# First chunk of a state-space layer: skip term on TensorE, gelu from PSUM, weighed inputs in PSUM, factors made half a turn ahead

## Chip, cores and metric

One Trainium2 chip; the program runs on 8 cores, each with 2 of the 16 prompts and 16 of the 128 decode sequences. The time is that of the slowest core in device microseconds, lower is better; the kernel before is timed by the median of three runs.

## The reference, cut to what matters

```python
def s5_mixer(u, h0, a, log_dt, b, c, d_skip, w_glu):   # 64 groups of 16 channels, a 64-dim complex state each
    ab, bb = s5_discretize(a, log_dt, b)
    bu = einsum('blgc,gnc->blgn', u, bb)
    x = associative_scan(ab, bu)
    y = real(einsum('blgn,gcn->blgc', x, c))
    y = y.reshape(bsz, length, D_MODEL) + d_skip * u        # the skip term
    z = gelu(y) @ w_glu
    gate_in, gate = split(z, 2)
    return gate_in * sigmoid(gate)

# layer 0: x = x + s5_mixer(rmsnorm(x)); x = x + relu(rmsnorm(x) @ w_up)**2 @ w_down
# layer 1: sliding-window attention over a shared K/V, then the same kind of MLP
```

## The kernel before

A core's 4,096 prompt rows are cut into 4 chunks for the state-space layer and 8 units of 512 rows for everything behind it. In a chunk, block `g` covers 8 of the 64 groups in two halves `h`: it turns the inputs (`ut`), makes and weighs them by cosines and sines (`x`), scans (`scan`), weighs the states (`m`), multiplies them out (`y`), adds the skip term `du` and applies gelu (`ge`), and turns the result for the gate matmuls (`tg`). Chunk 0 (blocks 0 to 7) runs before any large matmul; between its steps `tables` builds the factors of the blocks to come (`ml`, `w1`, `w2`, `w3`), which are also stored for the later chunks, and the decode sequences' own steps (`sx`, `sy`) and the casts of the weights to bf16 are interleaved. Chunks 1 to 3 (blocks 8 to 31) run between the large matmuls. `plan` writes one list of steps that every engine goes through in order, and `place` gives each step its PSUM bank.

Of the kernel before, what the change touches and what calls it, by code (L numbers as in the profile page):

```python
# [7 lines left out]
F32 = mybir.dt.float32  # L8
# [8 lines left out]
NG = 64  # L17
# [92 lines left out]
class Mem:  # L110
# [91 lines left out]
    def lay_out(self):  # L202
# [75 lines left out]
        self.ssqs = sb("ssqs", [64, 1], F32)  # L278
        self.srstd = sb("srstd", [64, 1], F32)
        self.sXT = self.nc.alloc_sbuf_tensor_at("sXT_l0", [128, 8, 64], BF16, offset=self.sb_base + dead_a2)  # L280
        self.ssg = self.nc.alloc_sbuf_tensor_at("ssg_l0", [64, 256], F32, offset=self.sb_base + dead_mask)
# [147 lines left out]
class Program:  # L429
# [11 lines left out]
    def sp_setup(self, e, w):  # L441
# [15 lines left out]
        for r in range(8):  # L457
            for s in range(2):
                e.dma_start(out=m.x0[r][s * 64:(s + 1) * 64], in_=self.x_rows(0, s, r)).then_inc(*S["x0_loaded%d" % (r // 2)].dma(r // 2))
        e.dma_start(out=m.Dv[:], in_=m.ssm_d[0].partition_broadcast(128)).then_inc(*S["skip_loaded"].dma("all"))  # L460
        for dst, src in ((m.Dg, m.ssm_d[0]), (m.Dgain, m.norm_mix[0])):
# [221 lines left out]
    def dve_dv(self, e, w):  # L683
        m, S = self.m, self.S
        w.wait_ge(*S["skip_loaded"].at("all"))
        e.tensor_tensor(out=m.Dv[:], in0=m.Dv[:], in1=m.gB[:], op=ALU.mult).then_inc(*S["dve_setup"].up("skip"))

# [30 lines left out]
    def plan(self):  # L718
# [27 lines left out]
        P.extend([("w1", 0, 0), ("w2", 0, 0), ("td", 0), ("w3", 0, 0), ("xn", 0, 0), ("xn", 0, 1), ("w1", 0, 1), ("w2", 0, 1), ("ml", 1, 0), ("w3", 0, 1), ("cast",), ("cast",), ("xn", 0, 2), ("xn", 0, 3)])  # L746
        P.extend([("w1", 1, 0), ("w2", 1, 0), ("ml", 1, 1), ("ta", 0), ("w3", 1, 0), ("td", 1), ("cast",), ("cast",), ("dv",)] + [("xn", 0, r) for r in range(4, 8)] + [("tst", 0), ("tsa", 0), ("w1", 1, 1), ("w2", 1, 1), ("w3", 1, 1), ("tsa", 1), ("cast",), ("cast",)])
        P.extend([("sh0", 0), ("sh0", 1), ("shw", 0), ("shw", 1), ("sbp",), ("sut",), ("du", 0)])
        for g in range(8):
# [177 lines left out]
    def tables(self, g):  # L927

        a = g + 2
        A = [[("ml", a, 0), ("w1", a, 0)], [("w2", a, 0)], [("ml", a, 1), ("w1", a, 1), ("w3", a, 0)], [("w2", a, 1), ("w3", a, 1), ("tsa", a)]]  # L930
        if a > 7:
            A = [[]] * 4
        B = ([("ta", g + 1)] + ([("td", g + 2)] if g < 2 else []) + [("tst", g + 1)]) if g < 3 else []
        C = [("cast",)] if g < 6 else []
        return B + A[0] + A[1] + C + A[2] + C + A[3]
# [18 lines left out]
    def s5_block(self, g):  # L954

        first, last = g % 8 == 0, g % 8 == 7
        if g < 8:

            return [s for s in self.s5_steps(g, first, last) if s[0] not in ("tabe", "tabt", "tabw") and s != ("du", 0)]
        return self.s5_steps(g, first, last)  # L960
# [17 lines left out]
    def s5_tail(self, c):  # L978
        return [("cy", c), ("y", c * 8 + 7, 1), ("ge", c * 8 + 7)] + ([("st", c), ("sst", c)] if c == 3 else [])

# [23 lines left out]
    def place(self, P):  # L1004

        light = {"ut": "ut_out", "x": "x_weighed", "y": "y_summed", "tg": "tg_out", "cy": "carried", "st": "state_out",
                 "tx": "tx_out", "kt": "kt_out", "qt": "qt_out", "sc": "s_biased", "pv": "o_normed", "ot": "ot_out", "w1": "w1_out", "w2": "w2_out", "w3": "w3s_out"}
        light.update({"sut": "ut16_out", "sh0": "sh0_out", "shw": "sh_weighed", "sx": "sx_weighed", "sy": "sy_out", "sgt": "sgt_out", "sho": "sho_out", "sgl": "sgl_mult", "stx": "stx_out",
# [7 lines left out]
                     "skv": lambda: [("kvq", 7, 0)], "sq": lambda j: [("kvq", 7, 1 + j)], "so": lambda j: [("o", 7, j)]})  # L1016
        self.wtiles, self.closing_step = [], {}
        number, final = {}, {}
        for i, s in enumerate(P):
# [12 lines left out]
        for i, s in enumerate(P):  # L1032
# [4 lines left out]
            if k in light:  # L1037
# [9 lines left out]
                for b in banks:  # L1047
                    used[b] = i
                sig = (light[k], args)
            elif k in heavy:  # L1050
                sig = (heavy[k], args)
                if k == "up":
                    banks = [args[2] % 2]
                elif k == "down":
                    banks = [2 + args[4]]
                    sig = (heavy[k], args[:3] + args[4:])
                else:
                    banks = [2 + args[1] % 4]
# [190 lines left out]
    def pe_prompt(self, e, w):  # L1249
        do = {"vt": self.pe_vt, "sut": self.pe_sut, "sh0": self.pe_sh0, "shw": self.pe_shw, "sx": self.pe_sx, "sy": self.pe_sy, "sgt": self.pe_sgt, "sho": self.pe_sho, "sgl": self.pe_sgl, "stx": self.pe_stx,  # L1250
              "sup": self.pe_sup, "sdn": self.pe_sdn, "skv": self.pe_skv, "sq": self.pe_sq, "skt": self.pe_skt, "sqt": self.pe_sqt, "snw": self.pe_snw, "skk": self.pe_skk, "ssc": self.pe_ssc,
# [48 lines left out]
    def pe_w3(self, e, w, g, h, b, before):  # L1300
# [4 lines left out]
        e.matmul(m.banks[b][:, 0:512], lhsT=m.swapb[:], rhs=self.table("W3", g, h).rearrange("p g k -> p (g k)"), start=True, stop=True).then_inc(*S["w3_turned"].up((g, h)))  # L1305

    def pe_ut(self, e, w, g, b, before):
        m, S = self.m, self.S
        w.wait_ge(*S["x_normed"].at(g // 8 * 8 + 7))
        self.free(w, before)  # L1310
        bkb = m.banks[b][:].bitcast(BF16)
        for gl in range(8):
            ins = e.transpose(out=bkb[:, gl * 128:(gl + 1) * 128], in_=m.HNg[:, (g % 8) * 8 + gl].rearrange("p s c -> p (s c)"), identity=m.identb[:])
        ins.then_inc(*S["u_turned"].up(g))

    def pe_x(self, e, w, g, h, k, b, before):
# [7 lines left out]
        ins.then_inc(*S["x_made"].up((g, h, k)))  # L1324

    def pe_y(self, e, w, g, h, b, before):
        m, S = self.m, self.S
        w.wait_ge(*S["m_made"].at((g, h)))
        if g >= 8:
            w.wait_ge(*S["tw_loaded%d" % h].at(g))  # L1330
        else:
            w.wait_ge(*S["w3s_out"].at((g, h)))
            w.wait_ge(*S["w2_out"].at((g, h)))
        self.free(w, before)
        W2, W3, W3s = self.table("W2", g, h), self.table("W3", g, h), self.table("W3s", g, h)
        hm = m.Hm[h]
        for q in range(4):
            out = m.banks[b][:, q * 128:(q + 1) * 128]
            e.matmul(out, lhsT=hm[:, 0, q, :], rhs=W3[:, q, :], start=True, stop=False)
            e.matmul(out, lhsT=hm[:, 1, q, :], rhs=W3s[:, q, :], start=False, stop=False)  # L1340
            ins = e.matmul(out, lhsT=m.UT[g % 2][:, 4 * h + q, :], rhs=W2[:, q, :], start=False, stop=True)
        ins.then_inc(*S["y_made"].up((g, h)))
# [137 lines left out]
    def act_prompt(self, e, w):  # L1480
        do = {"rt": self.act_rt, "m": self.act_m, "sns": self.act_sns, "snu": self.act_snu, "vt": self.act_vt, "sbo": self.act_sbo, "sbp": self.act_sbp, "sut": self.act_sut, "sh0": self.act_sh0, "sy": self.act_sy, "sge": self.act_sge, "sho": self.act_sho, "sgl": self.act_sgl, "sn": self.act_sn,
              "sup": self.act_sup, "sqn": self.act_sqn, "skt": self.act_skt, "sqt": self.act_sqt, "snw": self.act_snw, "skk": self.act_skk, "ssc": self.act_ssc,
              "ta": self.act_ta, "w1": self.act_w1, "w2": self.act_w2, "w3": self.act_w3, "gains": self.act_gains, "xq": self.act_xq, "xn": self.act_xn, "ut": self.act_ut, "ge": self.act_ge, "tg": self.act_tg, "st": self.act_st,
              "ss": self.act_ss, "up": self.act_up, "glu": self.act_glu_step, "kvq": self.act_kvq, "kvn": self.act_kvn,
# [88 lines left out]
    def act_ut(self, e, w, g, b, before):  # L1573
# [4 lines left out]
        e.copy(out=m.UT[g % 2][:].rearrange("p g k -> p (g k)"), in_=m.banks[b][:].bitcast(BF16)[:, 0:1024]).then_inc(*S["ut_out"].up((g,)))  # L1578

    def act_ge(self, e, w, g):  # L1580
        m, S = self.m, self.S
# [60 lines left out]
    def act_glu_step(self, e, w, u, i, b, before, ns):  # L1642
# [8 lines left out]
        if u == 1 and i == 0:  # L1651
            w.wait_ge(*S["y_summed"].at((7, 1)))
        if i >= 4:
# [105 lines left out]
    def dve_x(self, e, w, g, h, k, b, before):  # L1759
# [4 lines left out]
        if k and (g or h):  # L1764
            w.wait_ge(*S["x_added" if g < 8 or (g == 8 and not h) else "x_summed"].at((g, 0) if h else (g - 1, 1)))
        e.tensor_tensor(out=m.tB[:] if k else m.tA[h][:, :, :, 2:66], in0=xv, in1=ins_b(self.table("S" if k else "C", g, h), 2, 2), op=ALU.mult).then_inc(*S["x_weighed"].up((g, h, k)))  # L1766
        if k and g < 8:
            xs = m.tA[h][:, :, :, 2:66]
            w.wait_ge(*S["x_weighed"].last())
            e.tensor_tensor(out=xs, in0=xs, in1=m.tB[:], op=ALU.add).then_inc(*S["x_added"].up((g, h)))  # L1770

# [25 lines left out]
    def dve_y(self, e, w, g, h, b, before):  # L1797
        m, S = self.m, self.S
        w.wait_ge(*S["y_made"].at((g, h)))
        w.wait_ge(*S["du_made"].at(g))  # L1800
# [209 lines left out]
    def pool_du(self, e, w, g):  # L2010
        m, S = self.m, self.S
        gsl = slice((g % 8) * 8, (g % 8 + 1) * 8)
        if g:
            w.wait_ge(*S["y_summed"].at((g - 1, 1)))
        else:
            w.wait_ge(*S["dve_setup"].at("skip"))
        w.wait_ge(*S["x_normed"].at(g // 8 * 8 + 7))
        e.tensor_tensor(out=m.du[:].rearrange("p t (g c) -> p g t c", g=8), in0=m.HNg[:, gsl, :, :],  # L2018
# [774 lines left out]
```

## Time and profile before

| | |
|---|---|
| time, median of three runs | 3059.41 us (3050.8 to 3438.86) |
| the profiled execution's own time | 3047.7 us |
| its span, slowest core (core 3) | 3046.1 us |
| spans of the 8 cores | 2998.7 to 3046.1 us |
| busy: PE, DVE, ACT, POOL | 92%, 41%, 36%, 34% |
| DVE busy in 100 to 250 us | 42.67, 42.41 and 45.79 us of each 50 |
| PE busy in 100 to 250 us | 33.76, 35.75 and 35.64 us of each 50 |
| PE busy in 250 to 300 us | 35.07 us of 50 |

PE is TensorE, PEld its weight loads, DVE VectorE, ACT ScalarE, POOL GpSimd, SP the engine that issues most DMA. PEclk is TensorE's granted clock as a share of full speed. Busy shares of the whole span are averages over stages with different limits, so a change in one stage is read from that stage: blocks 0 to 7 lie between about 96 and 250 us.

### The profile page before, as it was taken

How to read it: one execution, taken by the hardware profiler on the slowest of the kernel's cores; microseconds unless marked ns; L12 is line 12 of the kernel's file. 1: busy time of each engine (PE TensorE's matmuls, PEld its weight loads, DVE VectorE, ACT ScalarE, POOL GpSimd, SP SyncE). 2: the span in 40 equal slices, each digit the busy share in tenths (PEclk: the TensorE clock that was granted, in tenths of full speed). 3: DMA queues.
4: the chain of work that ended last, by engine and by line, in shares of the span. 5: the costliest groups of instructions: out<-in, count | busy, mean ns of one | idle time of the engine just before them, and what ended most of it. 6: DMA issues, size and time to landing. Idle time of an engine off the chain costs nothing.

```text
span 3046.1 us, 48825 instructions; the slowest of 8 cores (2998.7 to 3046.1 us)
## 1 busy us (share of the span) xinstructions
PE 2795.3 (92%) x16771; PEld 1411.7 (46%) x16771; DVE 1261.1 (41%) x2186; ACT 1110.4 (36%) x2108; POOL 1032.9 (34%) x1196
## 2 busy tenths in 40 slices
PE   4576899799999989999999899999999999999999
PEld 3564344344444445444444444444444444444453
DVE  6884355343333535220343444444334443543301
ACT  5433532433225222313252543526253434434120
POOL 3432554536345352515140321304040403215040
PEclk9687999999999999999999999999999999999899
DMA  8999688779598886846544435445354545355234
GB/s 167 160 140 196 160 229 234 203 229 240 165 239 211 238 225 197 220 155 198 191 166 165 167 139 177 155 144 191 139 189 144 187 145 185 126 166 132 97 126 142
DMA packets 153598, 539.10 MB, mean 177 GB/s; under 512 B 17580, under 2 KB 75340, under 8 KB 111180
## 3 DMA queue, kind: packets, MB, share of 16 engines
q1 hardware_dynamic: 101484, 490.61, 49.9%
q0 software_dynamic: 51152, 45.09, 12.9%
q8 instruction: 141, 2.31, 0.3%
q14 instruction: 101, 0.83, 0.1%
q10 hardware_dynamic: 720, 0.26, 0.0%
HBM read 531.65 MB, written 96.14 MB: 206 GB/s over the span
## 4 chain that ended last, share of the span: by engine, by line
PE 78%; DMA 9%; DVE 6%; issue 3%; ACT 2%; POOL 1%; SPq 1%; DVEq 0%; ACTq 0%; POOLq 0%
PE bank L1394 27%; PE bank L1384 25%; PE bank L1404 5%; PE bank L1415 5%; DMA W<-wup 4%; PE bank L1425 4%; DMA xst<-xp 2%; DMA trb<-sTr 2%; PE bank L1375 1%; PE bank L1453 1%; PE bank L2349 1%; PE bank L1465 1%; DMA Ya<-y 1%; DVE Gs L1786 1%; PE bank L1296 1%
## 5 line engine op out<-in xcount | busy, mean ns | idle before, releaser
L1384 PE MATMUL bank<-XT,W 128*128 128x512 bf16 x4096 | 946.3, 383 | 54.0 <-DMA W<-wup 26.7
L1394 PE MATMUL bank<-W,Hh 128*128 128x512 bf16 x4096 | 938.6, 382 | 1.5 <-DMA W<-wdn 1.5
L2031 POOL TENSOR_TENSOR Hh<-Hh 128x512 bf16<-128x512 bf16 x512 | 550.0, 1078 | 701.8 <-ACT Hh L1637 700.6
L1384 PEld LDWEIGHTS bank<-XT,W 128*128 128x128 bf16 x4096 | 386.0, 98 | 497.8 <-issue 93.7
L1394 PEld LDWEIGHTS bank<-W,Hh 128*128 128x128 bf16 x4096 | 389.5, 98 | 449.4 <-issue 29.6
L1637 ACT ACTIVATE Hh<-bank 128x512 bf16<-128x512 f32 x512 | 305.5, 598 | 618.4 <-PE bank L1384 615.6
L1905 DVE TENSOR_TENSOR scf<-bank,bias 128x512 f32<-128x512 f32 x248 | 160.5, 686 | 353.7 <-PE bank L1453 350.6
L1404 PE MATMUL bank<-W,XTg 128*128 128x512 bf16 x1024 | 230.6, 387 | 8.5 <-DVE du L1850 4.0
L1702 ACT ACTIVATE exb<-scf 128x512 bf16<-128x512 f32 x248 | 151.2, 626 | 232.2 <-DVE scf L1905 168.9
L1955 POOL TENSOR_SCALAR rstd<-ssq 128x1 f32<-128x1 f32 x96 | 25.7, 267 | 519.0 <-ACT HNt L1620 513.9
L1404 PEld LDWEIGHTS bank<-W,XTg 128*128 128x128 bf16 x1024 | 100.8, 99 | 135.4 <-issue 22.8
L1858 DVE TENSOR_TENSOR R<-bank,R 128x512 f32<-128x512 f32 x128 | 87.9, 689 | 154.7 <-PE bank L1394 154.7
L1850 DVE TENSOR_TENSOR HNt<-bank,HNt 128x256 f32<-128x256 f32 x112 | 47.0, 424 | 249.2 <-ACT HNt L1655 249.0
L2004 POOL TENSOR_TENSOR tA<-tA,tB 128x512 f32<-128x512 f32 x48 | 61.8, 1287 | 249.1 <-DVE tB L1766 249.1
L1786 DVE TENSOR_TENSOR_SCAN Gs<-tA,mhalf,RT 128x264 f32<-128x264 f32 x128 | 138.7, 1125 | 0.0
L1620 ACT ACTIVATE HNt<-R 128x1024 bf16<-128x1024 f32 x96 | 100.9, 1052 | 74.1 <-DVE R L1930 43.9
L1425 PE MATMUL bank<-W,OTt 128*128 128x512 bf16 x512 | 115.9, 385 | 10.8 <-ACT OTt L1711 10.8
L2026 POOL TENSOR_TENSOR R<-R,HNt 128x256 f32<-128x256 f32 x112 | 81.0, 728 | 115.9 <-DVE HNt L1850 94.4
L1415 PE MATMUL bank<-W,XTq 128*128 128x512 bf16 x512 | 112.3, 379 | 0.3 <-DVE Qb L1890 0.3
L1828 DVE TENSOR_SCALAR HNt<-R,rstd 128x1024 bf16<-128x1024 f32 x96 | 86.1, 906 | 61.4 <-POOL rstd L1957 61.4
L2018 POOL TENSOR_TENSOR du<-HN,Dv 128x1024 f32<-128x1024 bf16 x32 | 74.6, 2331 | 105.1 <-DVE yt L1806 105.1
L1766 DVE TENSOR_TENSOR tA<-bank,trb 128x512 f32<-128x512 f32 x48 | 33.0, 687 | 182.1 <-DMA trb<-sTr 163.9
(376 smaller groups left out, 3037.5 us busy)
## 6 DMA issues: line engine op xcount, KB each, us to landing
W<-wup SPq DMA_DIRECT2D x128, 1024.0 KB, 6.8
W<-wdn SPq DMA_DIRECT2D x128, 1024.0 KB, 5.3
W<-wglu SPq DMA_DIRECT2D x28, 1024.0 KB, 7.3
W<-wkvq SPq DMA_DIRECT2D x24, 1024.0 KB, 5.0
wyb<-sWy SPq DMA_DIRECT2D x48, 384.0 KB, 10.4
wup<-w_up POOLq DMA_DIRECT2D x16, 1024.0 KB, 48.0
wdn<-w_down POOLq DMA_DIRECT2D x16, 1024.0 KB, 62.7
R<-xp SPq DMA_DIRECT2D x8, 2048.0 KB, 22.0
```

Of the source, the lines that this page charges most:

```text
L1384: ins = e.matmul(m.banks[b][:, 0:512], lhsT=W[:, kt, (ft % 4) * 128:(ft % 4 + 1) * 128], rhs=m.XT[:, kt, :], start=(kt == 0), stop=(kt == 7))
L1394: ins = e.matmul(m.banks[b][:, 0:512], lhsT=m.Hh[:, ft, r * 128:(r + 1) * 128], rhs=W[:, f, :], start=(ft == 0), stop=(ft == 31))
L1404: ins = e.matmul(m.banks[b][:, 0:512], lhsT=m.XTg[u % 2][:, kt, r * 128:(r + 1) * 128], rhs=W[:, kt, :], start=(kt == 0), stop=(kt == 7))
L1415: ins = e.matmul(m.banks[b][:, 0:512], lhsT=xt[:, kt, r * 128:(r + 1) * 128], rhs=W[:, kt, :], start=(kt == 0), stop=(kt == 7))
L1425: ins = e.matmul(m.banks[b][:, 0:512], lhsT=m.OTt[:, kt, r * 128:(r + 1) * 128], rhs=W[:, kt, :], start=(kt == 0), stop=(kt == 7))
L1620: e.activation(out=m.HNt[:, r, :], in_=self.slot(tag, u)[:, r, :], func=AF.Square, scale=SCALE_D, accum_out=m.ssq[:, r:r + 1]).then_inc(*S ...
L1637: e.activation(out=m.Hh[:, ft, :], in_=m.banks[b][:, 0:512], func=AF.Relu).then_inc(*S["relu"].up((l, u, ft)))
L1702: e.activation(out=m.exb[(h % 2) * 2 + kb][:], in_=m.scf[h % 2][:], func=AF.Exp).then_inc(*S["s_exp"].up((B, h, kb)))
L1786: e.tensor_tensor_scan(out=G[:, s].rearrange("p g k -> p (g k)"), data0=x[:, s].rearrange("p g k -> p (g k)"), data1=rho, initial=m.mhalf[ ...
L1858: e.tensor_tensor(out=res, in0=m.banks[b][:, 0:512], in1=res, op=ALU.add).then_inc(*S["mlp_added"].up((l, u, dh, r)))
L1905: e.tensor_tensor(out=m.scf[a][:], in0=m.banks[b + a][:, 0:512], in1=m.bias[:, kb, 4 * h:4 * h + 4, :].rearrange("p l k -> p (l k)"), op=A ...
L2031: e.tensor_tensor(out=m.Hh[:, ft, :], in0=m.Hh[:, ft, :], in1=m.Hh[:, ft, :], op=ALU.mult).then_inc(*S["squared"].up((l, u, ft)))
```

## The change

For blocks 0 to 7 alone:

- The skip term: ScalarE scales each of the 8 transposed input tiles by a column `Dcol` (`ud`), and TensorE adds it to `y` in PSUM with 8 fp32 matmuls against the identity. GpSimd's `du` and VectorE's two additions in `dve_y` are left out. `du` and `yt` hold the scaled inputs in turn.
- Gelu: ScalarE reads the PSUM bank in two halves (`gh`) in place of one call on `yt`.
- The product with the cosines is written back to its PSUM bank, and the addition reads it there.
- `Dcol` is made once (`dc`). The factor products `ml` of a block come half a turn earlier, and trigonometric steps (`td`, `ta`, `tst`) are spread over blocks 0, 2 and 4.

```diff
...
+        self.Dcol = sb("Dcol", [128, NG], F32)
+        self.D0, self.D1, self.D01 = self.yt[0:64, 0, 0:16], self.yt[0:64, 0, 16:32], self.yt[0:64, 1, :]
...
+        for dst, src in ((m.D0, m.ssm_d[0]), (m.D1, m.norm_mix[0])):
+            e.dma_start(out=dst, in_=src.rearrange("(g c) -> g c", c=16)).then_inc(*S["skip_loaded"].dma())
...
     def dve_dv(self, e, w):
...
+        e.tensor_tensor(out=m.D01.rearrange("g (s c) -> g s c", c=16), in0=ins_b(m.D0, 1, 8), in1=ins_b(m.D1, 1, 8), op=ALU.mult).then_inc(*S["dve_setup"].up("skip columns"))
...
     def dve_gains(self, e, w):
...
-        P.extend([("w1", 1, 0), ("w2", 1, 0), ("ml", 1, 1), ("ta", 0), ("w3", 1, 0), ("td", 1), ("cast",), ("cast",), ("dv",)] + [("xn", 0, r) for r in range(4, 8)] + [("tst", 0), ("tsa", 0), ("w1", 1, 1), ("w2", 1, 1), ("w3", 1, 1), ("tsa", 1), ("cast",), ("cast",)])
-        P.extend([("sh0", 0), ("sh0", 1), ("shw", 0), ("shw", 1), ("sbp",), ("sut",), ("du", 0)])
+        P.extend([("w1", 1, 0), ("w2", 1, 0), ("ml", 1, 1), ("ta", 0), ("w3", 1, 0), ("cast",), ("cast",), ("dv",), ("dc",)] + [("xn", 0, r) for r in range(4, 8)] + [("tst", 0), ("tsa", 0), ("ml", 2, 0), ("w1", 1, 1), ("w2", 1, 1), ("w3", 1, 1), ("tsa", 1), ("ml", 2, 1), ("cast",), ("cast",)])
+        P.extend([("sh0", 0), ("sh0", 1), ("shw", 0), ("shw", 1), ("sbp",), ("sut",)])
...
     def tables(self, g):
...
-        A = [[("ml", a, 0), ("w1", a, 0)], [("w2", a, 0)], [("ml", a, 1), ("w1", a, 1), ("w3", a, 0)], [("w2", a, 1), ("w3", a, 1), ("tsa", a)]]
+        ml = lambda h: [("ml", a + 1, h)] if a < 7 else []
+        A = [[("w1", a, 0)], [("w2", a, 0)] + ml(0), [("w1", a, 1)], [("w2", a, 1)] + ml(1) + [("w3", a, 0), ("w3", a, 1), ("tsa", a)]]
...
-        B = ([("ta", g + 1)] + ([("td", g + 2)] if g < 2 else []) + [("tst", g + 1)]) if g < 3 else []
+        B = [(k, g // 2 + 1) for k in ("td", "ta", "tst")] if g in (0, 2, 4) else []
...
-            return [s for s in self.s5_steps(g, first, last) if s[0] not in ("tabe", "tabt", "tabw") and s != ("du", 0)]
+            S = []
+            for s in self.s5_steps(g, first, last):
+                if s[0] in ("tabe", "tabt", "tabw"):
+                    continue
+                S.append({"du": ("ud", g), "ge": ("gh", g - 1, 1)}.get(s[0], s))
+                if s == ("m", g, 1):
+                    S.append(("gh", g, 0))
+            return S
...
     def s5_steps(self, g, first, last):
...
     def s5_tail(self, c):
-        return [("cy", c), ("y", c * 8 + 7, 1), ("ge", c * 8 + 7)] + ([("st", c), ("sst", c)] if c == 3 else [])
+        return [("cy", c), ("y", c * 8 + 7, 1), ("ge", c * 8 + 7) if c else ("gh", 7, 1)] + ([("st", c), ("sst", c)] if c == 3 else [])
...
     def attend(self, blocks, unit):
...
     def place(self, P):
...
-                 "tx": "tx_out", "kt": "kt_out", "qt": "qt_out", "sc": "s_biased", "pv": "o_normed", "ot": "ot_out", "w1": "w1_out", "w2": "w2_out", "w3": "w3s_out"}
+                 "tx": "tx_out", "kt": "kt_out", "qt": "qt_out", "sc": "s_biased", "pv": "o_normed", "ot": "ot_out", "w1": "w1_out", "w2": "w2_out", "w3": "w3s_out", "dc": "dc_out"}
...
+        self.y_bank, self.x_bank = {}, {}
...
+                if k == "y" and args[0] < 8:
+                    self.y_bank[args] = banks[0]
+                    sig = ("gelu", args[0] if args[1] else ("first half", args[0]))
+                if k == "x" and args[0] < 8 and not args[2]:
+                    self.x_bank[args[:2]] = banks[0]
+                    sig = ("x_added", args[:2])
...
+    def pe_dc(self, e, w, b, before):
+        m, S = self.m, self.S
+        w.wait_ge(*S["dve_setup"].at("skip columns"))
+        self.free(w, before)
+        e.transpose(out=m.banks[b][:, 0:64], in_=m.D01, identity=m.identf[0:64, 0:64]).then_inc(*S["dc_turned"].up(()))
+
+    def act_dc(self, e, w, b, before):
+        m, S = self.m, self.S
+        w.wait_ge(*S["dc_turned"].at(()))
+        e.copy(out=m.Dcol[:], in_=m.banks[b][:, 0:64]).then_inc(*S["dc_out"].up(()))
+
     def pe_ut(self, e, w, g, b, before):
...
+
+    def skip(self, g):
+        return (self.m.yt if g % 2 else self.m.du)[:]
...
     def pe_y(self, e, w, g, h, b, before):
...
+            w.wait_ge(*S["ud_made"].at(g))
...
-            ins = e.matmul(out, lhsT=m.UT[g % 2][:, 4 * h + q, :], rhs=W2[:, q, :], start=False, stop=True)
+            ins = e.matmul(out, lhsT=m.UT[g % 2][:, 4 * h + q, :], rhs=W2[:, q, :], start=False, stop=g >= 8)
+            if g < 8:
+                ins = e.matmul(out, lhsT=self.skip(g)[:, 4 * h + q, :], rhs=m.identf[:], start=False, stop=True)
...
     def pe_tg(self, e, w, g, b, before):
...
+
+    def act_ud(self, e, w, g):
+        m, S = self.m, self.S
+        w.wait_ge(*S["ut_out"].at((g,)))
+        if g >= 2:
+            w.wait_ge(*S["y_made"].at((g - 2, 1)))
+        w.wait_ge(*S["dc_out"].at(()))
+        for q in range(8):
+            e.activation(out=self.skip(g)[:, q, :], in_=m.UT[g % 2][:, q, :], func=AF.Copy, scale=m.Dcol[:, g * 8 + q:g * 8 + q + 1]).then_inc(*S["ud_made"].up(g))
+
+    def act_gh(self, e, w, g, h):
+        m, S = self.m, self.S
+        w.wait_ge(*S["y_made"].at((g, h)))
+        e.activation(out=m.GLg[g % 8][:, :, h * 64:(h + 1) * 64].rearrange("p t (g c) -> p g t c", g=4), in_=m.banks[self.y_bank[g, h]][:].rearrange("p (g t c) -> p g t c", g=4, t=8),
+                     func=AF.Gelu_apprx_tanh).then_inc(*S["gelu"].up(g if h else ("first half", g)))
...
     def act_ge(self, e, w, g):
...
-        e.tensor_tensor(out=m.tB[:] if k else m.tA[h][:, :, :, 2:66], in0=xv, in1=ins_b(self.table("S" if k else "C", g, h), 2, 2), op=ALU.mult).then_inc(*S["x_weighed"].up((g, h, k)))
+        e.tensor_tensor(out=m.tB[:] if k else xv if g < 8 else m.tA[h][:, :, :, 2:66], in0=xv, in1=ins_b(self.table("S" if k else "C", g, h), 2, 2), op=ALU.mult).then_inc(*S["x_weighed"].up((g, h, k)))
...
-            e.tensor_tensor(out=xs, in0=xs, in1=m.tB[:], op=ALU.add).then_inc(*S["x_added"].up((g, h)))
+            x0 = m.banks[self.x_bank[g, h]][:].rearrange("p (g s k) -> p g s k", g=4, s=2)
+            e.tensor_tensor(out=xs, in0=x0, in1=m.tB[:], op=ALU.add).then_inc(*S["x_added"].up((g, h)))
...
     def dve_scan(self, e, w, g, h):
...
     def dve_y(self, e, w, g, h, b, before):
...
+        if g < 8:
+            return
...
     def pool_du(self, e, w, g):
...
-        if g:
+        if g > 8:
...
+            w.wait_ge(*S["y_made"].at((7, 1)))
...
```

## Rows read from the trace of the kernel before

**Rows 1.** Busy us by engine in a window: PE, PEld, DVE, ACT, POOL, PEclk, DMA share, GB/s

```profile
200.00:250.00 50.00, 35.64 (x352) 30.34 (x349) 45.79 (x65) 18.14 (x40) 16.53 (x16) 0.77 1.03 155
```

**Rows 2.** Groups by line in 95 to 265 us: busy, mean ns | idle before, releaser

```profile
L2018 POOL TENSOR_TENSOR du<-HN,Dv 128x1024 f32<-128x1024 bf16 x7 | 17.2, 2454 | 78.8 <-DVE yt L1806 78.8
...
L1806 DVE TENSOR_TENSOR yt<-bank,du 128x512 f32<-128x512 f32 x16 | 10.9, 681 | 4.4 <-PE bank L1341 4.4
...
L1286 PE MATMUL bank<-identf,L 128*128 128x128 f32 x40 | 9.2, 318 | 0.0
```

**Rows 3.** Chain of waits, 90 to 300 us: start us, us, what

```profile
180.93 0.61 DVE R L1743
...
190.32 2.56 DVE R L1743
...
212.56 2.55 DVE R L1743
...
236.30 27.90 DMA Ya<-y
```

More of the change, by code:

```diff
@@ L1249, in pe_prompt @@
     def pe_prompt(self, e, w):
-        do = {"vt": self.pe_vt, "sut": self.pe_sut, "sh0": self.pe_sh0, "shw": self.pe_shw, "sx": self.pe_sx, "sy": self.pe_sy, "sgt": self.pe_sgt, "sho": self.pe_sho, "sgl": self.pe_sgl, "stx": self.pe_stx,
+        do = {"dc": self.pe_dc, "vt": self.pe_vt, "sut": self.pe_sut, "sh0": self.pe_sh0, "shw": self.pe_shw, "sx": self.pe_sx, "sy": self.pe_sy, "sgt": self.pe_sgt, "sho": self.pe_sho, "sgl": self.pe_sgl, "stx": self.pe_stx,
               "sup": self.pe_sup, "sdn": self.pe_sdn, "skv": self.pe_skv, "sq": self.pe_sq, "skt": self.pe_skt, "sqt": self.pe_sqt, "snw": self.pe_snw, "skk": self.pe_skk, "ssc": self.pe_ssc,
@@ L1482, in act_prompt @@
               "sup": self.act_sup, "sqn": self.act_sqn, "skt": self.act_skt, "sqt": self.act_sqt, "snw": self.act_snw, "skk": self.act_skk, "ssc": self.act_ssc,
-              "ta": self.act_ta, "w1": self.act_w1, "w2": self.act_w2, "w3": self.act_w3, "gains": self.act_gains, "xq": self.act_xq, "xn": self.act_xn, "ut": self.act_ut, "ge": self.act_ge, "tg": self.act_tg, "st": self.act_st,
+              "ta": self.act_ta, "w1": self.act_w1, "w2": self.act_w2, "w3": self.act_w3, "gains": self.act_gains, "xq": self.act_xq, "xn": self.act_xn, "ut": self.act_ut, "ge": self.act_ge, "gh": self.act_gh, "ud": self.act_ud, "dc": self.act_dc, "tg": self.act_tg, "st": self.act_st,
               "ss": self.act_ss, "up": self.act_up, "glu": self.act_glu_step, "kvq": self.act_kvq, "kvn": self.act_kvn,
@@ L1651, in act_glu_step @@
         if u == 1 and i == 0:
-            w.wait_ge(*S["y_summed"].at((7, 1)))
+            w.wait_ge(*S["y_made"].at((7, 1)))
         if i >= 4:
@@ L2016, in pool_du @@
             w.wait_ge(*S["dve_setup"].at("skip"))
+            w.wait_ge(*S["y_made"].at((7, 1)))
         w.wait_ge(*S["x_normed"].at(g // 8 * 8 + 7))
```

## Prediction

> Where the change acts, blocks 0 to 7 before the first large matmul, VectorE bounds the kernel: it is busy 45.79 of 50 us there, TensorE 35.64 [rows 1]. A block takes 22.2 us, the distance between the same factor product in two blocks, 190.32 and 212.56 us on the chain of waits [rows 3]. The rest of the program, over 2,700 us, is nearly all TensorE and is untouched.
>
> What goes: two additions of 0.68 us on VectorE, 1.4 us a block, and GpSimd's product of 2.45 us [rows 2]. That product is not on the chain by itself, but VectorE's factor product takes 2.56 us in some places and 0.61 us in another [rows 3]; I read this as VectorE being held up while GpSimd works, so that some 2 us a block more come free. The product kept in PSUM does not shorten VectorE's work. What comes: eight fp32 identity matmuls of about 0.32 us, 2.6 us a block [rows 2]; TensorE then has 15.8 + 2.6 = 18.4 us in a block (35.64 of 50, times 22.2) and becomes as tight as VectorE [rows 1, 3]. ScalarE has room (18.14 of 50) [rows 1].
>
> Sum: 22.2 falls to about 19, so 3.2 us times 8 blocks is 26 us. Part is lost behind the blocks: the DMA engines are full (share 1.03) and a small DMA on the chain takes 27.9 us to land [rows 1, 3], and these bytes stay the same. I keep 22 of the 26 us.
>
> The strongest way to the other side: the transfers, not VectorE, set when the first large matmuls run, and TensorE's additional fp32 work lengthens the blocks, for 3070 us, slower by 0.3%.
>
> I predict 3037 us, range 3010 to 3058. Faster by over 2%: 3%; within 2%: 96%; slower by over 2%: 1%.

## The result

The changed kernel takes 3032.39 us, the median of 16 runs (3023.35 to 3069.16). The kernel before, measured in the same sessions, takes 3050.66 us. The ratio is 0.9948, with a 95% interval of 0.9935 to 0.9962: 15.9 us faster (0.0052 times 3050.66), between 11.6 and 19.8 us. Ratios here and below leave disturbed executions out.

The page of the kernel after, slowest core (core 0): span, busy time of each engine.

```profile
span 3023.2 us, 48839 instructions; the slowest of 8 cores (2997.9 to 3023.2 us)
...
PE 2779.5 (92%) x16600; PEld 1420.9 (47%) x16900; DVE 1231.1 (41%) x2171; ACT 1130.8 (37%) x2183; POOL 1019.5 (34%) x1188
```

Windows of the kernel after, on core 3 as before. The third line answers to [rows 1].

```profile
100.00:150.00 50.00, 40.88 (x410) 36.47 (x408) 42.17 (x58) 29.92 (x64) 21.55 (x22) 0.90 1.08 148
150.00:200.00 50.00, 43.13 (x410) 39.38 (x407) 40.44 (x61) 30.15 (x65) 18.88 (x21) 0.86 1.09 168
200.00:250.00 50.00, 38.60 (x336) 31.48 (x334) 25.04 (x42) 25.20 (x64) 7.04 (x10) 0.83 1.00 194
```

In 100 to 200 us TensorE is now busy 41 to 43 of 50 us, as much as VectorE. In the third window VectorE falls from 45.79 to 25.04 us: on this core the last blocks, in which no factors are built any more, lie in it, and the blocks end at 241 us.

Groups by line of the kernel after, 95 to 245 us on core 3. They answer to [rows 2].

```profile
L1839 DVE TENSOR_TENSOR_SCAN Gs<-tA,mhalf,RT 128x264 f32<-128x264 f32 x30 | 22.0, 773 | 0.0
L1378 PE MATMUL bank<-identf,du 128*128 128x128 f32 x64 | 19.4, 397 | 0.0
...
L1378 PE MATMUL bank<-identf,yt 128*128 128x128 f32 x64 | 16.1, 338 | 0.0
...
L1795 DVE TENSOR_TENSOR R<-Cb,c2R 128x512 f32<-128x512 f32 x10 | 10.2, 1016 | 0.0
```

GpSimd's `du` and VectorE's additions into `yt` are gone. Two things are to be seen. The factor product L1743, now L1795, has a mean of 1016 ns, and it had 1314 ns before in 95 to 265 us. And the new fp32 matmuls stand twice as often as the code calls them: 8 a block are 64 in 8 blocks, and the rows show 64 + 64.

To find where the time went, three moments were read on each core, as first and last start of the lines: the first and last `y` matmul of blocks 0 to 7, the first gate matmul, and the first matmul of the first MLP ("up"). Means over the 8 cores of each profiled execution, in us. The executions are not all on one chip, so a difference of 2 or 3 us is not read from this table; the ratios are taken on the same chip.

| kernel | blocks, first to last `y` | first gate to first up matmul | first up matmul at | ratio to before (95%) |
|---|---|---|---|---|
| before | 161.1 | 86.8 | 355.4 | 1 |
| after | 149.5 | 91.0 | 345.8 | 0.9948 (0.9935 to 0.9962) |
| before, GpSimd's skip product left out | 140.4 | 92.1 | 344.4 | 0.9973 (0.9942 to 1.0005) |
| before, with order and PSUM input alone | 150.7 | 90.7 | 346.6 | 0.9961 (0.9940 to 0.9983) |
| before, with skip term and gelu alone | 149.2 | 88.5 | 347.1 | 0.9984 (0.9967 to 1.0001) |
| after, 16 casts in flight | 142.9 | 93.1 | 342.1 | 0.9957 (0.9936 to 0.9977) |
| after, decode stores spread | 147.4 | 79.9 | 331.9 | 0.9931 (0.9906 to 0.9957) |
| after, both of these | 142.2 | 81.3 | 329.6 | 0.9912 (0.9884 to 0.9939) |

The blocks became 11.6 us shorter and the gate stretch behind them 4.2 us longer; the first up matmul comes 9.6 us earlier. Behind it nothing was changed: from there to the end of the span are 2667.5 us before and 2665.9 us after, in these means. So the traces, one execution of each kernel, place 9.6 of the 15.9 us in front of the first up matmul; where the other 6 us come from they don't show.

What TensorE did in the blocks, from the start of their first to the end of their last `y` matmul, in us, mean of the 8 cores. A wait is put down to the instruction that ended it in the profile.

| kernel | length | TensorE busy | waiting for VectorE's factor products | for ScalarE's scaled inputs | other waits | VectorE busy |
|---|---|---|---|---|---|---|
| before | 161.5 | 110.2 | 36.6 | | 14.7 | 138.4 |
| after | 150.2 | 116.5 | 0 | 25.6 | 8.1 | 108.1 |
| before, GpSimd's skip product left out | 140.8 | 108.7 | 15.5 | | 16.6 | 117.0 |
| before, with order and PSUM input alone | 151.1 | 104.6 | 0 | | 46.5 | 131.3 |
| before, with skip term and gelu alone | 149.9 | 122.5 | 2.5 | 17.6 | 7.3 | 105.7 |
| after, 16 casts in flight | 143.8 | 117.9 | 0 | 18.7 | 7.2 | 108.5 |

The change takes 30 us of work from VectorE and ends TensorE's waits for factor products. A new wait stands in their place: TensorE waits for the inputs that ScalarE scales.

### The profile page after: what moved, and what is told of

It reads as the page before. It is cut to its first block, busy times and chain, and to the rows that moved or that the text cites. A ratio compares the mean times of both kernels' runs of the same rounds, so it can differ in the third digit from the quotient of the medians.

```text
span 3023.2 us, 48839 instructions; the slowest of 8 cores (2997.9 to 3023.2 us)
## 1 busy us (share of the span) xinstructions
PE 2779.5 (92%) x16600; PEld 1420.9 (47%) x16900; DVE 1231.1 (41%) x2171; ACT 1130.8 (37%) x2183; POOL 1019.5 (34%) x1188
## 4 chain that ended last, share of the span: by engine, by line
PE 77%; DMA 7%; DVE 5%; issue 4%; ACT 3%; SPq 1%; POOL 1%; another core or an unknown queue 1%; DVEq 0%; ACTq 0%; POOLq 0%
PE bank L1431 27%; PE bank L1421 25%; PE bank L1452 5%; PE bank L1441 4%; PE bank L1462 4%; DMA W<-wup 3%; DMA xst<-xp 2%; PE bank L1412 1%; PE bank L1490 1%; SPq L2297 1%; DMA trb<-sTr 1%; PE bank L2405 1%; PE bank L1502 1%; PE bank L1354 1%
## 5 line engine op out<-in xcount | busy, mean ns | idle before, releaser
L1421 PE MATMUL bank<-XT,W 128*128 128x512 bf16 x3975 | 927.0, 382 | 55.1 <-DMA W<-wup 24.9
L1431 PE MATMUL bank<-W,Hh 128*128 128x512 bf16 x3979 | 921.6, 382 | 8.7 <-issue 2.2
L1441 PE MATMUL bank<-W,XTg 128*128 128x512 bf16 x1002 | 228.2, 386 | 13.9 <-DVE HNt L1905 4.6
L1754 ACT ACTIVATE exb<-scf 128x512 bf16<-128x512 f32 x248 | 151.1, 625 | 233.0 <-DVE scf L1960 170.0
L2010 POOL TENSOR_SCALAR rstd<-ssq 128x1 f32<-128x1 f32 x96 | 25.6, 267 | 516.0 <-ACT HNt L1672 510.8
L1839 DVE TENSOR_TENSOR_SCAN Gs<-tA,mhalf,RT 128x264 f32<-128x264 f32 x128 | 130.3, 1059 | 0.0
L1883 DVE TENSOR_SCALAR HNt<-R,rstd 128x1024 bf16<-128x1024 f32 x96 | 86.8, 913 | 61.9 <-POOL rstd L2012 61.9
L1900 DVE TENSOR_SCALAR XT<-bank,gcol 128x512 bf16<-128x512 bf16 x128 | 55.5, 477 | 90.5 <-PE bank L1412 90.5
```

Source lines behind the costliest of these rows:

```text
L1421: ins = e.matmul(m.banks[b][:, 0:512], lhsT=W[:, kt, (ft % 4) * 128:(ft % 4 + 1) * 128], rhs=m.XT[:, kt, :], start=(kt == 0), stop=(kt == 7))
L1431: ins = e.matmul(m.banks[b][:, 0:512], lhsT=m.Hh[:, ft, r * 128:(r + 1) * 128], rhs=W[:, f, :], start=(ft == 0), stop=(ft == 31))
L1441: ins = e.matmul(m.banks[b][:, 0:512], lhsT=m.XTg[u % 2][:, kt, r * 128:(r + 1) * 128], rhs=W[:, kt, :], start=(kt == 0), stop=(kt == 7))
L1754: e.activation(out=m.exb[(h % 2) * 2 + kb][:], in_=m.scf[h % 2][:], func=AF.Exp).then_inc(*S["s_exp"].up((B, h, kb)))
L1839: e.tensor_tensor_scan(out=G[:, s].rearrange("p g k -> p (g k)"), data0=x[:, s].rearrange("p g k -> p (g k)"), data1=rho, initial=m.mhalf[ ...
```

## What held VectorE before

Timeline of the kernel before, core 3, VectorE and GpSimd together in one block: start us, us, engine, instruction.

```profile
189.87 2.45 POOL L2018 TENSOR_TENSOR du<-HN,Dv 128x1024 f32<-128x1024 bf16 x1 [10.18 <-DVE yt L1806]
190.24 2.63 DVE L1743 TENSOR_TENSOR R<-Cb,c2R 128x512 f32<-128x512 f32 x1
192.26 0.83 POOL L1968 DMA_DIRECT2D wdn<-w_down  x1
192.97 3.01 DVE L1745 TENSOR_TENSOR R<-R,R 128x512 f32<-128x512 f32 x1
193.05 1.12 POOL L1978 TENSOR_TENSOR Lt<-Ba,rr 128x512 f32<-128x512 f32 x1
194.06 0.68 POOL L1982 TENSOR_TENSOR L2a<-Bb,c2L 128x256 f32<-128x256 f32 x1
194.64 0.67 POOL L1982 TENSOR_TENSOR L2b<-Bb,c2L 128x256 f32<-128x256 f32 x1
...
196.24 0.77 PE L1296 MATMUL bank<-R,Lt 128*128 128x128 f32 x2 [5.03 <-DVE R L1745]
```

Read the ends, not only the lengths. The product L1743 ends at 192.87, half a us behind `du` (192.32). The addition L1745 starts with GpSimd's `Lt` and ends at 195.98, behind the last of its three products (195.31). Both VectorE instructions read two operands from SBUF; alone such an instruction takes 0.69 us. So VectorE's work follows GpSimd's, which started before it or with it, in place of running beside it, and TensorE waits 5.03 us for the factors (the bracket of the last row). Over the blocks of this core (101 to 263 us) these waits of TensorE are the largest (what it waited for: us in total, times, longest):

```profile
PE bank L1296 <- DVE R L1745: 35.6, 10, 7.0
```

An obvious rival is that GpSimd itself was late with its own factor products `Lt`, which stand behind `du` in its order. The profile puts no wait of TensorE or VectorE in the blocks down to GpSimd, on any core.

The Trainium skill, "SBUF — State Buffer", section "SBUF: two separate sides", states that VectorE and GpSimd share one pair of ports as an exclusive lock, which a VectorE operation with two SBUF inputs also needs against a GpSimd operation that reads SBUF; the ends above agree.

The kernel after, timeline of VectorE on core 3:

```profile
148.16 0.93 DVE L1794 TENSOR_TENSOR R<-Ca,c1R 128x512 f32<-128x512 f32 x1
149.01 1.10 DVE L1795 TENSOR_TENSOR R<-Cb,c2R 128x512 f32<-128x512 f32 x1
150.22 0.76 DVE L1797 TENSOR_TENSOR R<-R,R 128x512 f32<-128x512 f32 x1
...
157.54 0.97 DVE L1794 TENSOR_TENSOR R<-Ca,c1R 128x512 f32<-128x512 f32 x1
158.43 1.54 DVE L1795 TENSOR_TENSOR R<-Cb,c2R 128x512 f32<-128x512 f32 x1
...
166.44 1.10 DVE L1794 TENSOR_TENSOR R<-Ca,c1R 128x512 f32<-128x512 f32 x1
```

The long instructions are 0.9 to 1.5 us. The product of one half comes at 148.16 and again at 166.44, 18.3 us a block where [rows 3] has 22.2; blocks 2 and 4 also carry a trigonometric step, which before ran ahead of the blocks or in blocks 0 and 1.

The blocks are not alike. From the first `y` matmul of one block to that of the next, mean of the 8 cores, are 30.9, 26.5, 22.4, 22.6, 22.7, 16.3 and 13.6 us before, and 15.8, 24.5, 19.1, 25.8, 19.8, 21.4 and 14.5 us after (15.7, 24.5, 19.3, 24.5, 19.4, 14.7 and 15.0 us where 16 casts may be in flight, see below). Most of the gain lies in the first distance; it is 18.1 us with the order and the PSUM input alone, 25.2 us with the skip term alone. The two distances of 24.5 us hold the trigonometric steps, and the last ones, where no factors are built, had nothing to give. ScalarE shows why, timeline of the kernel after on core 3:

```profile
172.56 1.01 ACT L1615 COPY UT<-bank 128x1024 bf16<-128x1024 bf16 x1 [4.41 <-PE bank L1344]
175.00 1.06 ACT L1532 ACTIVATE tr<-tr 128x1024 f32<-128x1024 f32 x1 [1.44 <-DVE tr L1782]
176.08 1.28 ACT L1533 ACT_TABLE_LOAD   x1
...
179.79 1.28 ACT L1629 ACT_TABLE_LOAD   x1
181.08 0.60 ACT L1629 ACTIVATE HN<-bank 128x512 bf16<-128x512 f32 x1
181.58 2.43 ACT L1624 ACTIVATE du<-UT,Dcol 128x128 f32<-128x128 bf16 x8
```

The turned inputs `UT` are there at 173.57 us and scaled only from 181.58, behind the trigonometric functions, two table loads of 1.28 us and a gelu. TensorE's `y` matmuls wait 4.66 us for them; with 16 casts in flight the two such waits behind trigonometric steps are 10.9 of the 18.7 us on this core.

## The experiments

### GpSimd's skip product left out of the kernel before

```diff
-            return [s for s in self.s5_steps(g, first, last) if s[0] not in ("tabe", "tabt", "tabw") and s != ("du", 0)]
+            return [s for s in self.s5_steps(g, first, last) if s[0] not in ("tabe", "tabt", "tabw", "du")]
...
-        w.wait_ge(*S["du_made"].at(g))
+        w.wait_ge(*S["du_made"].at(g if g >= 8 else 0))
```

> The kernel before, with GpSimd's skip product left out for blocks 1 to 7 (block 0's product is added in their place, so the skip term of those blocks is not computed); VectorE's additions and all else stay. Theory A (VectorE's factor products and the addition behind them, 2.6 and 3.0 us instead of 0.69 us each, are held up by GpSimd's product and what follows it): they fall by 2 us a block or more, a block takes 19.5 to 20.5 us instead of 22.3, the last y matmul ends 12 to 20 us earlier and the ratio is 0.993 to 0.996. Rival B (GpSimd's product costs VectorE nothing, the gain comes from VectorE's own removed additions and the new order): no more than 3 us, ratio 0.998 to 1.001.

Measured: the blocks take 140.4 us in place of 161.1, and the ratio is 0.9973 (0.9942 to 1.0005). Timeline of VectorE on core 3, the same two instructions and the next block's:

```profile
160.76 0.69 DVE L1743 TENSOR_TENSOR R<-Cb,c2R 128x512 f32<-128x512 f32 x1
161.55 0.69 DVE L1745 TENSOR_TENSOR R<-R,R 128x512 f32<-128x512 f32 x1
...
178.07 0.68 DVE L1743 TENSOR_TENSOR R<-Cb,c2R 128x512 f32<-128x512 f32 x1
```

2.63 and 3.01 us have become 0.69 us each, and the next block's product follows 17.3 us later, with VectorE's two additions still in place. Over all eight blocks VectorE's busy time falls from 138.4 to 117.0 us, 2.7 us a block, and the length by 20.7 us, 2.6 us a block. For the stretch this is theory A, and rival B's 3 us are excluded. In this pair GpSimd's `Lt` products, which ran beside L1745 before, no longer meet it either. The whole kernel's ratio decides nothing: its interval meets A's 0.993 to 0.996, B's 0.998 to 1.001 and, by 0.0005, no change. The blocks could have been shorter still: GpSimd now waits for casts of weights, 29 to 69 us by core up to 265 us (a wait told of below), and their length spreads from about 130 to 150 us over the cores.

### The order of the factor products, and the input in PSUM, alone

The kernel before with the lines of the diff on `ml`, `td`, `ta`, `tst` and on `x_bank`; skip term and gelu as before.

```diff
-        A = [[("ml", a, 0), ("w1", a, 0)], [("w2", a, 0)], [("ml", a, 1), ("w1", a, 1), ("w3", a, 0)], [("w2", a, 1), ("w3", a, 1), ("tsa", a)]]
+        ml = lambda h: [("ml", a + 1, h)] if a < 7 else []
+        A = [[("w1", a, 0)], [("w2", a, 0)] + ml(0), [("w1", a, 1)], [("w2", a, 1)] + ml(1) + [("w3", a, 0), ("w3", a, 1), ("tsa", a)]]
...
+            x0 = m.banks[self.x_bank[g, h]][:].rearrange("p (g s k) -> p g s k", g=4, s=2)
+            e.tensor_tensor(out=xs, in0=x0, in1=m.tB[:], op=ALU.add).then_inc(*S["x_added"].up((g, h)))
```

> The kernel before with only the factor products half a turn ahead, the trigonometric steps spread, and the weighed input kept in PSUM; the skip term and gelu are as before. Theory A (the skip term's move is what pays): 0 to 6 us, ratio 0.998 to 1.000. Rival C (TensorE waited for the factor products, 35.6 us in 100 to 250 us on core 3, and their earlier place is what pays): 10 us or more, ratio at most 0.997.

Measured: 0.9961 (0.9940 to 0.9983), blocks 150.7 us. This is rival C's number, about 12 us, and a miss for theory A. Groups of VectorE on core 3, 105 to 225 us:

```profile
L1750 DVE TENSOR_TENSOR R<-R,R 128x512 f32<-128x512 f32 x8 | 9.1, 1140 | 0.8
...
L1748 DVE TENSOR_TENSOR R<-Cb,c2R 128x512 f32<-128x512 f32 x8 | 7.6, 946 | 0.0
```

In the same window before, these groups had means of 1466 and 1453 ns. So the new order pays in part by the same route: the long instructions are shorter. And the factors are ready before TensorE asks for them: its waits for them fall from 36.6 us to none, while its other waits grow from 14.7 to 46.5 us.

### Skip term and gelu alone

The kernel after with the order of the factor products and the place of the weighed input put back.

```diff
-            x0 = m.banks[self.x_bank[g, h]][:].rearrange("p (g s k) -> p g s k", g=4, s=2)
-            e.tensor_tensor(out=xs, in0=x0, in1=m.tB[:], op=ALU.add).then_inc(*S["x_added"].up((g, h)))
+            e.tensor_tensor(out=xs, in0=xs, in1=m.tB[:], op=ALU.add).then_inc(*S["x_added"].up((g, h)))
```

> The kernel before with only the skip term on TensorE and gelu read from PSUM; the order of the factor products and the place of the weighed input are as before. Theory A (the skip term's move is what pays): 10 to 15 us, ratio 0.995 to 0.997, and the long factor products on VectorE shrink to about 1 us. Rival C (the order is what pays): 0 to 6 us or slower, since eight more fp32 matmuls stand between TensorE's waits for the factor products, ratio 0.998 to 1.003.

Measured: 0.9984 (0.9967 to 1.0001), blocks 149.2 us. The long products shrink to a mean of 754 and 710 ns on core 3 (105 to 225 us), as A said, but the ratio lies between the two forecasts and its interval meets both. The two parts alone shorten the blocks by 10.4 and 11.9 us, and together by 11.6 us: in part they remove one and the same cost, and in part something else limits the sum: TensorE's waits for ScalarE's scaled inputs (17.6 us here, 25.6 us together), and what the next run shows. (With skip term and gelu alone the first `y` matmul comes at 105.2 us, 3.5 us later than before, so that its last one is only 8.4 us earlier.)

### 16 casts of weights in flight

GpSimd issues the casts of the weights to bf16 as DMAs, and before each it waits until the cast 8 places earlier has landed. Waits of GpSimd on core 2 of the kernel after, 100 to 250 us (engine, line, what it waited for: us in total, times, longest), and the timeline of these issues:

```profile
POOL wdn L2023 <- DMA wup<-w_up: 60.1, 5, 23.1
```

```profile
197.09 0.84 POOL L2023 DMA_DIRECT2D wdn<-w_down  x1 [18.18 <-DMA wup<-w_up]
197.87 1.14 POOL L2033 TENSOR_TENSOR Lt<-Ba,rr 128x512 f32<-128x512 f32 x1
...
217.91 0.84 POOL L2023 DMA_DIRECT2D wdn<-w_down  x1 [16.76 <-DMA wup<-w_up]
241.88 0.84 POOL L2023 DMA_DIRECT2D wdn<-w_down  x1 [23.14 <-DMA wup<-w_up]
```

The factor product `Lt` comes at 197.87, behind an issue that stood 18.18 us. Before the change only one core had such a wait up to 265 us, of 1.1 us: the blocks were slow enough for the casts to keep up. The edit, with the readers of the casts changed to match:

```diff
-        if n >= 8:
-            w.wait_ge(*S["cast%d" % (n % 8)].at(n - 8))
+        if n >= 16:
+            w.wait_ge(*S["cast%d" % (n % 16)].at(n - 16))
```

> The changed kernel, but GpSimd may have 16 casts of weights in flight instead of 8, so that it waits for an old cast later or never. Theory A (the gain of the faster blocks is partly lost because GpSimd, which works in order, stands at a cast it can't issue yet, up to 23 us at a time, and the factor products behind it hold up the blocks): those waits are gone, the last block's y matmul ends near 240 us on every core (before the change 260 to 266, after it 240 to 272), and the ratio to the kernel before falls from 0.9948 to about 0.991 to 0.992. Rival B (the DMA engines, full in this stretch, are the limit, and the wait only shows it): the loop ends earlier, but the first gate or up matmuls wait for weights or rows instead, and the ratio stays at 0.994 to 0.996.

Measured: 0.9957 (0.9936 to 0.9977). The blocks take 141.3 to 144.3 us on all cores, where the kernel after takes 139.3 to 172.2: the waits were on the path; five of the eight cores had lost 3 us or more to them. But the gate stretch grows to 93.1 us, and the ratio is rival B's. Of the 6.6 us that the blocks give, 3.7 are left at the first up matmul, and at the end the ratio can't tell them from none.

### The stores of the decode state spread

What holds the gate stretch? SyncE of the kernel after, core 3, timeline:

```profile
242.49 3.46 SPq L1151 DMA_DIRECT2D xst<-xp  x4
246.28 24.14 SPq L2297 DMA_DIRECT2D sre_s<-Hko  x8
270.47 11.76 SPq L2297 DMA_DIRECT2D sim_s<-Hko  x8
282.32 2.26 SPq L1151 DMA_DIRECT2D xst<-xp  x2
```

Waits of ScalarE on the same core, 240 to 360 us, first line:

```profile
ACT HN L1581 <- DMA xst<-xp: 17.8, 4, 7.9
```

Sixteen stores of 32 KB hold SyncE for 36 us, and the next rows `xst` of chunk 1 are issued behind them. ScalarE waits for the rows, and its sigmoids of the gate stand behind that wait. On the mean of 8 cores this wait is 13.3 us before, 17.5 us after, 19.3 us with 16 casts in flight.

```diff
-                P.extend(([("sge",), ("sgt",), ("shs",)] if j == 0 else [("gains",)] if j == 1 else []) + [("sgl", j)])
+                P.extend(([("sge",), ("sgt",)] if j == 0 else [("gains",)] if j == 1 else []) + [("sgl", j)])
+            P.append(("shs", n))
```

> The changed kernel, with the 16 small stores of the decode state no longer issued in one go by SyncE right behind the first blocks (there they keep it busy for 36 us on core 3, from 246 to 282 us, and the third load of the next chunk's rows stands behind them), but two at a time, one pair behind each of the eight groups of gate matmuls. Theory Q (the gate matmuls, 86.8 us from the first to the first up matmul before the change, 91.0 us after it and 93.1 us with 16 casts in flight, are held by ScalarE waiting for rows that stand behind these stores in SyncE's queue): the stretch shortens to 80 to 85 us, the first up matmul comes 6 to 10 us earlier than in the changed kernel, and the ratio to the kernel before is 0.991 to 0.993. Rival B (the 16 DMA engines, 1.0 busy here, set how fast the rows and weights come, in whatever order they are issued): the stretch stays at 89 to 93 us and the ratio at 0.994 to 0.996.

Measured: 0.9931 (0.9906 to 0.9957). The gate stretch is 79.9 us, the first up matmul comes at 331.9 us, 13.9 us earlier than in the kernel after, more than the 6 to 10 us of theory Q. The ratio shows some 5 us of it, with an interval that overlaps that of the kernel after. Waits of ScalarE and timeline of SyncE, core 3:

```profile
ACT HN L1582 <- DMA xst<-xp: 4.5, 2, 2.7
```

```profile
277.72 1.10 SPq L1152 DMA_DIRECT2D xst<-xp  x2
278.86 0.75 SPq L2297 DMA_DIRECT2D sre_s<-Hko  x1
279.65 0.58 SPq L2297 DMA_DIRECT2D sim_s<-Hko  x1
```

The DMA engines are as busy as they were (share 1.04 in 250 to 300 us; 1.05 in the kernel after), so theory Q holds for the stretch and rival B, throughput, falls: it was the order in SyncE's queue.

### Both

The two edits above together.

```diff
+        if n >= 16:
+            w.wait_ge(*S["cast%d" % (n % 16)].at(n - 16))
...
+            P.append(("shs", n))
```

> The changed kernel with both: 16 casts in flight and the stores of the decode state spread over the gate matmuls. Theory Q: the first blocks end near 244.6 us on every core as with 16 casts alone, the gate stretch takes 80 to 86 us, the first up matmul comes at 330 to 335 us (355.4 before the change), ratio 0.989 to 0.992. Rival B: the gate stretch takes 91 to 95 us, so that what the blocks give is given back there, and the ratio is 0.994 to 0.996.

Measured: 0.9912 (0.9884 to 0.9939), blocks 142.2 us, gate stretch 81.3 us, first up matmul at 329.6 us. Theory Q again. The first up matmul comes 25.8 us earlier than before the change; 0.0088 times 3050.66 is 26.8 us at the end. Most of it is the spread stores: the 16 casts shorten the blocks by 5.2 us more (147.4 to 142.2), but only 2.3 us of that stand at the first up matmul, which this table can't tell from nothing.

## Why the prediction was right, and where its sum was not

The forecast was 3037 us, a gain of 22 us, with a range of 3010 to 3058; 3032.39 us was measured, a gain of 15.9 us (ratio 0.9948, 0.9935 to 0.9962). The 3037 us started from a median of three runs, 3059.41; the 16 runs of before have 3050.66. Direction, place and the main mechanism held. The sum was too large, and it missed two new waits. That the gain came out as near to 22 us as it did is in part luck: the blocks gave 11.6 us where 26 were forecast, the traces place 9.6 us in front of the first up matmul of the MLP, and the other 6 of the 15.9 us they don't place.

- **The main cause: GpSimd's and VectorE's work in the first eight blocks followed one another where it looked parallel.** The forecast said that VectorE's factor product is held up while GpSimd makes the skip product. With that product alone left out of the kernel before (the skip term of blocks 1 to 7 is then not computed), and VectorE's additions kept, the eight blocks fell from 161.1 to 140.4 us, the two long instructions of a block from 2.63 and 3.01 us to 0.69 us each, and TensorE's waits for VectorE's factor products from 36.6 to 15.5 us. This is shown for the stretch; the ratio of the whole kernel, 0.9973 (0.9942 to 1.0005), can't be told from no change. Some 2 us a block was forecast for the hold-up; VectorE's busy time fell by 2.7 us a block (138.4 to 117.0 us in all). It was not GpSimd's own lateness: in the blocks before, the profile puts no wait of TensorE or VectorE down to GpSimd. Both parts of the change relieve this: the new order, with the weighed inputs kept in PSUM, alone shortened the blocks by 10.4 us (ratio 0.9961, 0.9940 to 0.9983), the moved skip term and gelu alone by 11.9 us (0.9984, 0.9967 to 1.0001). How the 15.9 us divide between them stays open, since the two intervals overlap.
- **The wait that was left out: ScalarE, which "has room".** It is 18.14 of 50 us busy before, but the eight scaled inputs of a block stand behind other work in its order: in one block of core 3 the turned inputs were there at 173.57 us and scaled only from 181.58, behind trigonometric functions and gelu. TensorE waited 25.6 us for them in the eight blocks, 18.7 us with 16 casts in flight (means of 8 cores), in place of the 36.6 us for factor products. So VectorE's busy time in the blocks fell by 30 us (138.4 to 108.1), no less than the forecast's 3.4 us a block (1.4 and 2 us), and the blocks became only 11.6 us shorter.
- **The term that was mis-sized: eight fp32 matmuls of 0.32 us, 2.6 us a block.** They are 16 instructions a block in the trace, 128 in eight blocks, and keep TensorE busy for 35.5 us in all (19.4 + 16.1), 4.4 us a block. Yet TensorE's busy time in the blocks grew only from 110.2 to 116.5 us, at a granted clock of 0.87 where it was 0.75 before (core 3); how much of the added work the higher clock paid for was not separated. The forecast had TensorE at 18.4 of 19 us, that is 48 of 50; it is 41 to 43 of 50 us, about as full as VectorE.
- **The sum, 3.2 us times 8 blocks is 26 us:** with 16 casts in flight the blocks took 142.9 us, so 18.2 us is what the change gives where the casts don't interfere. The blocks are not eight equal ones. From block to block it was 30.9, 26.5, 22.4, 22.6, 22.7, 16.3 and 13.6 us before; with 16 casts in flight it is 15.7, 24.5, 19.3, 24.5, 19.4, 14.7 and 15.0 us. So 15.2 us come in the first distance and nothing in the last ones, where no factors are built. A trigonometric step, 3.1 us of VectorE on core 3 (1.22 + 0.69 + 1.23), moved from ahead of the blocks into them, and the factor products of one block left them for the stretch ahead; the first `y` matmul came no earlier (101.4 us, 101.7 before). Both were in the diff, and the sum left them out.
- **What was missing: GpSimd stands at the next cast of weights.** The faster blocks reach the casts before the cast eight places earlier has landed. GpSimd works in order, so factor products wait behind it, up to 23.1 us at a time on core 2. This took 6.6 us of the 18.2 on the mean (149.5 against 142.9 us with 16 in flight), and 29 us on one core (172.2 against 143.0). With 16 in flight the ratio was 0.9957 (0.9936 to 0.9977), no better than the changed kernel's: the stretch behind grew to 93.1 us.
- **The part lost behind the blocks:** 4 us were forecast, because the DMA engines are full and the bytes stay. The stretch from the first gate matmul to the first up matmul grew by 4.2 us. The size was right, the reason was not. ScalarE's wait for the next rows grew by as much, from 13.3 to 17.5 us. Spreading 16 small stores that stood ahead of the next rows in SyncE's queue shortened that stretch from 91.0 to 79.9 us, at the same load of the DMA engines.
- **The product kept in PSUM "does not shorten VectorE's work":** nearly so. The addition that now reads it from PSUM takes 0.691 to 0.692 us every time on core 3; from SBUF it took up to 1.2 us, with a median of 0.692.
- **The other side, transfers that set the first large matmuls and 3070 us:** half of it was there. Transfers ended waits behind the blocks and, as casts, in them. The blocks got shorter on seven cores; on one they got longer, 172.2 us against 160, by the casts and not by TensorE's added work (143.0 us with 16 in flight).

## What to carry to other kernels

Where two of VectorE's operands lie in SBUF, look at what GpSimd runs at that moment: compare the ends of the two, and price an operation taken off GpSimd by the VectorE instructions that ended with it, not by its own place on the chain. Count an fp32 matmul by the instructions that the trace has for it, not by calls in the code. An engine with room in its busy share can still be waited for: ask when in its order the new work is done. And before a saving is multiplied by a number of blocks, read the distance from block to block for each of them. When a stage is made faster, follow the in-order queues that feed from it, here casts issued by GpSimd and stores ahead of loads on SyncE: a wait that was always fulfilled in time can become the next limit, and a few small stores in another place may be worth as much as the stage itself (here the next stretch became 11.1 us shorter; the ratio went from 0.9948 to 0.9931, with intervals that overlap).

## What the runs showed of the hardware

- A VectorE addition with one operand in PSUM and one in SBUF took 0.691 to 0.692 us in all 16 cases; with both in SBUF it reached 1.20 us before the change, and 1.75 us in the run without GpSimd's skip product, with medians of 0.692 and 0.693 us.
- A VectorE factor product with both operands in SBUF, 0.69 us alone, took 2.63 us when GpSimd's 2.45 us product had started 0.37 us earlier; the addition behind it took 3.01 us beside three GpSimd products of 1.12, 0.68 and 0.67 us and ended 0.67 us behind the last of them.
- Issued back to back while the DMA engines were full, the first eight 32 KB stores cost SyncE a median of 2.59 us each, and up to 8.44 us; issued in pairs between other work they cost 0.37 to 0.78 us each on the same core, at the same load of the DMA engines (share 1.05 and 1.04 in 250 to 300 us). The next loads of the same queue were issued 36.0 us behind the first store in the one case, and 25.4 us in the other.
- An fp32 matmul with a 128x128 operand on each side stands in the trace as two instructions of 0.27 to 0.53 us.
